# A sixth place for expert weights, and the fifth and sixth asked for ahead of the slot table

## What was changed

The fifth place is asked for once the rows of x and h2 are stored and turned, no longer behind the table's reads and the gathers. A sixth place (`gs`, `ds`; expert 14) is added and asked for next, ahead of the table's reads but for half of its down weights. Room for it comes from moving small tensors, and from two row buffers `xo` in place of four. After experts 14 and 15 the rotating places are shifted by two (`(u + 2) % ROUND`). The place of an expert's up weights is told spent (`up_spent`) behind the first chunk of the next expert's second half, where before it was the first turn of rows or the first half of down; the matmuls of a further group (`up_more`) move ahead of that half.

The core of the diff (left out: the moves of small tensors between regions):

```diff
...
@@ -307,6 +309,12 @@
         xg = [moe(f"xg{s}", [P, D]) for s in range(2)]
         xT = [moe(f"xT{s}", [P, KT, P]) for s in range(2)]
         ysb = [moe(f"ysb{s}", [P, D // 2]) for s in range(4)]
+        xo = [moe("xo0", [OVER, D])]
+        otoks = moe("otoks", [P, (MORE + 1) * NE], I32)
+        sixth = Region(K4, K5 - 49152)
+        gs = [sixth("gs0", [P, 2, KT // 2, F]), Region(K3, K4)("gs1", [P, 2, KT // 2, F])]
+        ds = [sixth(f"ds{c}", [P, D]) for c in range(2)]
+        xo.append(sixth("xo1", [OVER, D]))
 
         xf = Region(0, NT * D * 4)("xf", [P, NT, D])
         gfb = Region(gfb_at, gfb_at + 4096)("gfb", [P, D])
...
@@ -437,13 +442,14 @@
             sem("up_done"), sem("up_tanh"), sem("act_half"), sem("act_ready"), sem("act_turned"), sem("aT_ready"),
             sem("down_done"), sem("y_ready"))
         expert_done, moe_done, up_spent = sem("expert_done"), sem("moe_done"), sem("up_spent")
-        m_rows = [sem(f"more_rows{u}") for u in range(4)]
+        m_rows = [sem(f"more_rows{u}") for u in range(2)]
         m_otok, m_osid, m_pe, m_act, m_vec, m_out = (
             sem("more_" + n) for n in ("otok", "osid", "pe", "act", "vec", "out"))
         fin_added, fin_ready, fin_summed = sem("fin_added"), sem("fin_ready"), sem("fin_summed")
         wr_in, cleared = sem("wr_in"), sem("cleared")
         down_in, down_from = [consts_in, rows_in, small_in, s0_in], [16, 8 * 16, 4 * 16, H * 16]
         fifth_in, fifth_down_in, fifth_from = ident_in, g1_in, 16
+        sixth_in, sixth_down_in, sixth_from, sixth_down_from = wr_in, states_out, (1 + NG) * 16, 6 * 16
 
         block = ctx.enter_context(nc.Block())
 
@@ -637,32 +643,41 @@
             sp.wait_ge(wout_done, NT + 1)
             load_expert(3, 3)
 
-            sp.wait_ge(tab_written, 2 * NT * 16)
-            for s in range(2):
-                sp.wait_ge(h2_stored[s], 16 * ((NT + 1 - s) // 2))
-            sp.wait_ge(logits_done, NT)
-            for q in range(4):
-                sp.dma_start(oraw[q * OVER:(q + 1) * OVER], tab[CAP * NE:, :].rearrange("(g r e) o -> r g (e o)", r=OVER, e=NE)).then_inc(
-                    slots_in, 16)
-
             for i in range(NT):
                 sp.wait_ge(x_in[i], 2 * 16)
             sp.wait_ge(h2_turned, NT + 1)
-            for t in xg_in:
-                sp.wait_ge(t, 16)
-            fifth = ROUND * FIFTH + ROUND - 1
+            fifth, sixth = ROUND * FIFTH + ROUND - 1, ROUND * FIFTH + ROUND - 2
             for n in range(2):
                 sp.dma_start(gl[:, n], w_gu[n][fifth]).then_inc(fifth_in, 16)
             for c in range(2):
                 sp.dma_start(wl[c][:, :], w_down[fifth, :, c, :]).then_inc(fifth_down_in, 16)
+            for s in range(2):
+                sp.wait_ge(h2_stored[s], 16 * ((NT + 1 - s) // 2))
+            sp.wait_ge(logits_done, NT)
+
+            def load_sixth_down(c):
+                sp.dma_start(ds[c][:, :], w_down[sixth, :, c, :]).then_inc(sixth_down_in, 16)
+
+            for k in range(2):
+                for n in range(2):
+                    sp.dma_start(gs[k][:, n], w_gu[n][sixth, :, k * KT // 2:(k + 1) * KT // 2, :]).then_inc(sixth_in, 16)
+            load_sixth_down(0)
+            sp.wait_ge(tab_written, 2 * NT * 16)
+            load_sixth_down(1)
+            for q in range(4):
+                sp.dma_start(oraw[q * OVER:(q + 1) * OVER], tab[CAP * NE:, :].rearrange("(g r e) o -> r g (e o)", r=OVER, e=NE)).then_inc(
+                    slots_in, 16)
+
             with sp.Fori(1, FIFTH) as it:
                 for u in range(ROUND):
                     load_behind(ROUND * (it - 1) + u + 1, ROUND * it + u, u)
-            for u in range(ROUND - 1):
+            for u in range(2):
                 load_behind(ROUND * (FIFTH - 1) + u + 1, ROUND * FIFTH + u, u)
-            with sp.Fori(FIFTH + 1, ROUNDS) as it:
+            for u in range(ROUND):
+                load_behind(ROUND * (FIFTH - 1) + u + 3, ROUND * (FIFTH + 1) + u, (u + 2) % ROUND)
+            with sp.Fori(FIFTH + 2, ROUNDS) as it:
                 for u in range(ROUND):
-                    load_behind(ROUND * (it - 1) + u + 1, ROUND * it + u, u)
+                    load_behind(ROUND * (it - 1) + u + 1, ROUND * it + u, (u + 2) % ROUND)
             sp.wait_ge(expert_done, ROUND * (ROUNDS - 1))
             for i in range(NT):
                 n = rows(i)
@@ -1246,8 +1261,8 @@
                         set_rows(0, column)
                         save_more(pool.snap(groups_done[pool]))
                         group_done(pool)
-                    if not last:
-                        first_further(e + ROUND, column + 2, u)
+                    if not (last and u >= 2):
+                        first_further(e + 2, column + 1, u % 2)
 
             def gather_more(g, column, s):
 
@@ -1281,8 +1296,8 @@
             link(nc.gpsimd.tensor_copy(otoks[:, 0:MORE * NE], past))
             link(nc.gpsimd.tensor_scalar(osids[:, :], slot_of, 4.0, cst[:, C_QUARTER:C_QUARTER + 1], ALU.mult, ALU.add))
             pool.wait_ge(routed, NT + 1)
-            for u in range(ROUND):
-                first_further(u, u // 2 + u % 2 * (NE // 2), u)
+            for u in range(2):
+                first_further(u, u * (NE // 2), u)
             rounds(pool, pool_round)
             large_experts(pool, large_expert)
             for u in range(ROUND):
@@ -2307,20 +2322,23 @@
             keep_going(8)
 
             count_groups(pe, "pe")
-            slot_groups = [pe.alloc_register(f"slot_groups{u}") for u in range(ROUND)]
+            slot_groups = [pe.alloc_register(f"slot_groups{u}") for u in range(2)]
             for r in slot_groups:
                 pe.reg_mov(r, 0)
             pe.wait_ge(routed, NT + 1)
 
-            def slot(it, u):
-
-                return ROUND if u == ROUND - 1 and isinstance(it, int) and it == FIFTH else u
-
-            def up_weights(v):
-                return gl if v == ROUND else gu[v]
+            def slot(it, u, behind):
+
+                if isinstance(it, int) and it == FIFTH and u >= 2:
+                    return ROUND + u % 2
+                return (u + 2) % ROUND if behind else u
+
+            def up_weights(v, c, columns):
+                t, c = (gs[c // (KT // 2)], c % (KT // 2)) if v == ROUND else (gl if v == ROUND + 1 else gu[v], c)
+                return t[:, :, c, columns]
 
             def down_weights(v, c):
-                return wl[c][:, :] if v == ROUND else wd[v][:, c, :]
+                return ds[c][:, :] if v == ROUND else wl[c][:, :] if v == ROUND + 1 else wd[v][:, c, :]
 
             def halves(bank, left, right, steps, width, start=0, end=None):
                 for c in range(start, end or steps):
@@ -2330,22 +2348,14 @@
 
             def up(v, bank, left, start=0, end=None):
 
-                return halves(bank, left, lambda c, g: up_weights(v)[:, :, c, g * P:(g + 1) * P], KT, 2 * P, start, end)
+                return halves(bank, left, lambda c, g: up_weights(v, c, slice(g * P, (g + 1) * P)), KT, 2 * P, start, end)
 
             def loads(it, u, behind):
 
-                return it if u == ROUND - 1 and behind else it + 1
-
-            def down(v, bank, a, first_tells):
-
-                def part(start, end):
-                    return halves(bank, lambda c: a[:, c * CAP:(c + 1) * CAP], lambda c, g: down_weights(v, c)[:, g * 512:(g + 1) * 512],
-                                  2, 512, start, end)
-
-                first = part(0, 1)
-                if first_tells:
-                    first.then_inc(up_spent, 1)
-                return part(1, 2)
+                return it if u < 2 and behind else it + 1
+
+            def down(v, bank, a):
+                return halves(bank, lambda c: a[:, c * CAP:(c + 1) * CAP], lambda c, g: down_weights(v, c)[:, g * 512:(g + 1) * 512], 2, 512)
 
             def quarters(left, right, steps, width):
 
@@ -2355,16 +2365,19 @@
                 return last
 
             def pe_up(it, u, start, end, behind=False):
-                s, v = u // 2, slot(it, u)
+                s, v = u // 2, slot(it, u, behind)
                 if start == 0:
                     if v == ROUND:
+                        pe.wait_ge(sixth_in, sixth_from + 4 * 16)
+                    elif v == ROUND + 1:
                         pe.wait_ge(fifth_in, fifth_from + 2 * 16)
                     else:
-                        pe.wait_ge(weights_in[u], tiles_in[u] + 2 * 16 * loads(it, u, behind))
+                        pe.wait_ge(weights_in[v], tiles_in[v] + 2 * 16 * loads(it, u, behind))
                     pe.wait_ge(xT_ready, 2 * it + s + 1)
                 last = up(v, u % 2, lambda c: xT[s][:, c, u % 2 * CAP:(u % 2 + 1) * CAP], start, end)
                 if end == KT:
                     last.then_inc(up_done, 1)
+                return last
 
             def turn_rows(it, u):
                 j = 2 * it + u // 2 + 1
@@ -2373,8 +2386,6 @@
                 pe.wait_ge(xT_ready, j)
```

(47 more changed lines are left out.)

## The computation

```python
def hier_moe(h, w_group, w_router, w_gate, w_up, w_down):
    g_logits = jnp.einsum('btd,dg->btg', h, w_group)
    g_idx = jnp.argmax(g_logits, axis=-1)
    ...
    top_p, top_i = lax.top_k(e_prob, TOP_K)          # TOP_K = 2, of the 8 experts of the group
    ...
    gate = jnp.einsum('btd,edf->btef', h, w_gate)
    up = jnp.einsum('btd,edf->btef', h, w_up)
    act = jax.nn.silu(gate) * up * combine[..., None]
    return jnp.einsum('btef,efd->btd', act, w_down)

x = x + jnp.einsum('bte,ed->btd', y, w_out)           # end of the mixer
x = x + hier_moe(rms_norm(x, norm2_g), ...)
y = rms_norm(x, final_g)
```

## Where the time went without the edit

| what | value |
|---|---|
| time, median of 3 runs | 693.1 us (691.57 to 694.29) |
| span of the profiled execution | 690.2 us |
| TensorE busy | 629.0 us (91%) |
| VectorE, ScalarE, GpSimd busy | 332.0, 208.0, 129.3 us |
| moved over all queues | 150.80 MB, mean 218 GB/s |
| chain that ended last: PE, DMA, DVE | 67%, 14%, 11% |
| PE idle before the up and down matmuls (L2328), until a load of `w_up` landed | 18.2 us |
| loads of `w_gate`, `w_up`, `w_down` to the rotating places | 31 each, 1,024 KB each; 11.7, 16.9, 17.4 us to landing |

### Profiler output for the unedited kernel

How to read it: one execution, slowest core, us unless ns; L and a number is a source line. 1 busy time by engine, 2 the same in 40 slices (tenths; PEclk the granted TensorE clock), 3 DMA queues, 4 the chain that set the end, 5 groups by cost and what they waited for, 6 DMA issues and landing times.

```text
span 690.2 us, 12844 instructions
## 1 busy us (share of the span) xinstructions
PE 629.0 (91%) x4674; PEld 449.8 (65%) x4675; DVE 332.0 (48%) x701; ACT 208.0 (30%) x451; POOL 129.3 (19%) x226
## 2 busy tenths in 40 slices
PE   5998999999989989999999999887989998899875
PEld 4998998999979879864555655443445554455421
DVE  4658687979986285357555732111111111112137
ACT  6464366631454362251111211111111111111114
POOL 0010010200530010310111263222224224122110
PEclk9999999999999999799999799989999999989996
DMA  9332332234091000048911549999999999999946
GB/s 287 73 91 65 92 92 76 79 93 74 1 345 53 1 2 1 1 149 297 333 61 62 206 154 412 413 410 415 415 378 400 399 413 417 417 359 407 398 153 247
DMA packets 74805, 150.80 MB, mean 218 GB/s; under 512 B 14964, under 2 KB 51144, under 8 KB 66543
## 3 DMA queue, kind: packets, MB, share of 16 engines
q1 hardware_dynamic: 69167, 141.30, 55.3%
q0 software_dynamic: 5568, 8.54, 3.4%
HBM read 140.92 MB, written 18.20 MB: 231 GB/s over the span
## 4 chain that ended last, share of the span: by engine, by line
PE 67%; DMA 14%; DVE 11%; ACT 3%; issue 3%; SPq 0%; POOLq 0%; DVEq 0%; POOL 0%; ACTq 0%
PE ps L2328 18%; PE ps L1942 17%; DMA gu<-w_up 13%; PE ps L2159 7%; PE ps L2037 5%; PE ps L2280 2%; PE ps L2354 2%; DVE yT L1410 2%; PE ps L2031 1%; PE ps L2375 1%; PE ps L2249 1%; PE ps L2110 1%; PE ps L1891 1%; PE ps L2416 1%; DVE wlo L1316 1%
## 5 line engine op out<-in xcount | busy, mean ns | idle before, releaser
L2328 PE MATMUL ps<-gu,xT 128*64 128x256 f32 x992 | 130.1, 407 | 22.0 <-DMA gu<-w_up 18.2
L1942 PE MATMUL ps<-hhi,whi 128*128 128x256 f32 (+1 forms) x416 | 118.7, 285 | 3.6 <-DVE wlo L1316 1.9
L2328 PEld LDWEIGHTS ps<-gu,xT 128*64 128x64 f32 x992 | 72.0, 144 | 74.2 <-issue 29.7
L1942 PE MATMUL ps<-hlo,whi 128*128 128x256 f32 (+1 forms) x416 | 117.3, 282 | 0.0
L1942 PE MATMUL ps<-hhi,wlo 128*128 128x256 f32 (+1 forms) x416 | 117.2, 282 | 0.0
L1942 PEld LDWEIGHTS ps<-hhi,whi 128*128 128x128 f32 x416 | 78.3, 188 | 7.1 <-issue 3.6
L1803 DVE SCALAR_TENSOR_TENSOR gact<-gth,ps 128x128 f32<-128x128 f32 x32 | 9.2, 288 | 151.3 <-ACT gth L1048 151.3
L1942 PEld LDWEIGHTS ps<-hhi,wlo 128*128 128x128 f32 x416 | 78.4, 189 | 0.0
L1942 PEld LDWEIGHTS ps<-hlo,whi 128*128 128x128 f32 x416 | 78.2, 188 | 0.0
L1239 POOL DMA_INDIRECT expert_rows<-ysb,scur x32 | 33.0, 1031 | 143.8 <-DVE ysb L1838 142.9
L2328 PE MATMUL ps<-wd,aT 128*64 128x512 f32 x248 | 59.4, 600 | 0.4 <-ACT aT L1052 0.4
(11 more groups left out here) (414 smaller groups left out, 958.8 us busy)
## 6 DMA issues: line engine op xcount, KB each, us to landing
gu<-w_gate SPq DMA_DIRECT2D x31, 1024.0 KB, 11.7
gu<-w_up SPq DMA_DIRECT2D x31, 1024.0 KB, 16.9
wd<-w_down SPq DMA_DIRECT2D x31, 1024.0 KB, 17.4
wraw<-w_in SPq DMA_DIRECT2D x26, 512.0 KB, 3.8
wout<-w_out SPq DMA_DIRECT2D x1, 4096.0 KB
yk<-expert_rows SPq DMA_DIRECT2D x8, 512.0 KB, 6.6
x<-x_prompt SPq DMA_DIRECT2D x4, 512.0 KB, 6.8
s<-state_delta SPq DMA_DIRECT2D x4, 512.0 KB, 6.4
```

The costliest lines, as they stand in the source:

```text
L1942: last = mm(ps[:, 2 * (n % 2) + half, 0:hi - lo], weights[:, c, :], h[:, c, lo:hi], start=c == 0 and j == 0, stop=c == KT - 1 and j == len ...
L2328: last = mm(ps[g * CAP:(g + 1) * CAP, bank, 0:width], left(c), right(c, g), start=c == 0, stop=c == steps - 1)
```

## Expected

The transfer of expert weights was taken to bound the kernel where the change acts. 693.1 - 10 (idle stretch filled) + 4 (later start) = 687; predicted 687.5 us, range 682 to 695.

## On the chip

Change in run time: +1.0%.

The changed kernel takes 699.72 us (697.95 to 702.89, 4 runs) against 692.37 us for the kernel before on the same chip: a ratio of 1.0102, 95% interval 1.0062 to 1.0142. It is 1% slower. The profiled execution has a span of 696.2 us, where that of before had 690.2.

What follows compares the result with a forecast made beforehand.

Steps and rivals of the forecast that it cites:

- the row buffers, put at "under 1 us": Further groups: halving the row buffers and moving a place's release behind one matmul chunk would cost under 1 us.
- The gain from the idle stretch: From 398 us: loads for the fifth and sixth places fill 11 idle microseconds; the stream ends about 10 us earlier.
- the 11.4 and the 1.5 us: Weight stream: if nothing else moved, it would end about 11.4 - 1.5 = 10 us earlier.
- The later start: Experts' start at 404.4 us: first gather lands later in full queues, so experts and reload begin some 4 us later.
- The strongest way to the other side: Experts' start: gathers wait 9 to 11 us behind weights, reloads 12 us later, 696 us; slower by over 0.5%: 0.14.

## Afterwards

### Why the prediction was wrong

I predicted 687.5 us, within 682 to 695, with a chance of 0.14 that the change is slower by over 0.5%. The changed kernel takes 699.7 us, 1.0% more than the kernel before.

**The main cause: the row buffers, put at "under 1 us".** The step that failed is the one that said that halving the row buffers for further groups, with the new release of a place, costs under 1 us; no row and no working stood behind that figure. Halving them also cut how far ahead their rows are gathered, from four experts to two, while GpSimd issues the gather only behind the scatter of a result. TensorE waited 11.1 us for three such gathers. With four buffers again and all else of the change kept, the kernel took 685.5 us, 14.2 us less than the changed kernel. With the two buffers and the gather merely issued before that scatter it took 684.4 us, 15.3 us less. The kernel before with only this part of the change took 704.0 us, 10.7 us more. It was lateness: at the first of the three, the gather was issued 2.9 us before TensorE could have used its rows, and took 6.3 us to land; issued ahead of the scatter it had 8.2 us.

**What the waits cost besides their own length.** Behind each wait TensorE ran slow. The kernel after, in the 8 us from each of the three turns of the gathered rows (columns: busy PE, PEld, DVE, ACT, POOL, granted clock, DMA share, GB/s):

```profile
541.00:549.00 8.00, 7.94 (x92) 5.47 (x94) 0.00 (x0) 0.66 (x2) 0.18 (x1) 0.59 0.68 265
566.00:574.00 8.00, 7.84 (x96) 5.31 (x98) 0.00 (x0) 0.66 (x2) 0.00 (x0) 0.66 0.55 219
601.30:609.30 8.00, 7.92 (x104) 5.32 (x106) 0.00 (x0) 0.66 (x2) 1.29 (x3) 0.79 1.03 413
```

The kernel before, from its first two turns:

```profile
538.00:546.00 8.00, 7.01 (x110) 4.88 (x110) 1.26 (x3) 0.94 (x3) 1.21 (x2) 1.00 1.03 387
556.50:564.50 8.00, 8.00 (x114) 5.16 (x114) 1.71 (x5) 1.16 (x4) 1.20 (x2) 1.00 1.02 410
```

The mean of the granted clock is 0.59, 0.66 and 0.79 behind gaps of 3.4, 4.9 and 2.8 us: part of each stretch ran at the lower of the two levels, 1.2 GHz (0.5), and part at 2.4 GHz (1.00). From the turn of the rows to the down matmuls of the group, the changed kernel takes 11.8, 11.3 and 10.5 us; with the gather issued sooner each of the three takes 8.9. That makes about 2.9 + 2.4 + 1.6 = 7 us besides the 11.1, some 18 in all. The kernel lost less than that, 14.2 us against four buffers: with four buffers TensorE waited 2.5 us for weights behind 538 us, and in the changed kernel not at all. The rest, about 1 us, was not traced. The Trainium skill, page "TensorE: Matmul & The Clock Gate", section "HAM oscillation — how this bites in real kernels", describes the same pattern: a wait for a transfer between batches of matmuls lets the clock drop, and the next batch of matmuls starts at the lower clock. The trace agrees: behind the first wait 16 matmuls take 3.68 us that otherwise take 1.95.

**Nor did the DMA stream make up for it.** In the waits themselves the queues still had work (405, 370 and 402 GB/s), but the first two of the stretches behind them show a DMA share of 0.68 and 0.55. SyncE asks for the next weights only when TensorE has spent a place, so a TensorE that stands still or runs slow delays the requests as well. SyncE's issues around the first wait, kernel after:

```profile
538.05 0.38 SPq L599 DMA_DIRECT2D wd<-w_down  x1
549.63 0.33 SPq L596 DMA_DIRECT2D gu<-w_gate  x1
```

These are 11.6 us without a request; in the kernel before the same pause is 8.6 us (538.50 to 547.13). The stage was bound by the queues before and by TensorE after: from 540 to 680 us, loads of `w_up` make up 23.9% of the chain of work that ended last in the kernel before, and none of it in the changed one, where the late gathers have 13.4%.

**The gain from the idle stretch: right, and near its size.** The prediction filled the 11 idle microseconds, for 10 us less some 4 us of later start, 6 net. Filled they were (408 GB/s in place of 72). Where the 11.4 and the 1.5 us come from of which it made the 10 it does not say. Worked out from the traces, the change moved 3.7 MB more than the kernel before from 398 to 409 us, 9 us of the stream at 412 GB/s, and 1.4 MB less from 409 to 434 us: an estimate of 5.5 us net. With the row loss taken out, the rest of the change gave 7.8 us with four buffers (ratio 0.9897, 0.9865 to 0.993) and 9.0 us with two buffers and the gather issued sooner, against the 6 forecast. Asking for both places late, with four buffers, gave 692.8 us, no gain (ratio 0.9994, 0.996 to 1.0028). So the gain comes from filling the idle queues. How much of it the fifth place asked for early would give without a sixth was not run.

**The later start: right, and near its size.** The prediction gave 4 us for the first gather landing in full queues. The first gathers landed in 7.9 us (median of three) in place of 4.3, TensorE waited 2.4 us for the first, and the first up matmul came 2.9 us later. Behind that wait too the clock was lower (0.69 from 409.6 to 417.4 us), so the first 48 up matmuls took 7.70 us in place of 5.40, and their end came 5.2 us later; the first reload came 3.7 us later. The Trainium skill, page "DMA: Bandwidth & Descriptors", section "Queues, rings and completion order", has each DMA engine take turns between the queues by packets. The trace agrees, in that the first gather, issued at 399.56, had landed by 406.99, while the sixth place's gate and up weights, asked for from 392.29 on, landed only after 409 us.

**The strongest way to the other side: right in direction, wrong in cause.** It had the first gathers wait behind all the weights, with the experts starting late, at 696 us, and the reloads 12 us later. That didn't happen: the first reload came 3.7 us later. That 696 lies near the measured 699.7 is luck. A counter-case was sought where the diff was large, at the start, and not at the small change that touched every further group.

Left open: the earlier release of a place (behind the first chunk of the next expert's second half) and the moved up matmuls of a further group were not tried alone. They are inside the 7.8 us, and also in the kernel with both places asked for late, which gained nothing over the kernel before.

### What to carry to other kernels

When a buffer is taken from a ring, count the lead in time and not in places: from the instruction that issues the next transfer, through what stands ahead of it on its engine, to the user. Here, at the first miss, 2.9 us of lead were left against 6.3 us of landing, and the three misses, 11.1 us in all, cost about 7 us more in slow matmuls. Where room is short, first look whether the transfer can be issued sooner: with the two buffers and the gather moved ahead of one wait, the kernel had all the gain, 684.4 us.

Where a stream is already bound by its transfers, look for idle time in front of it before adding a buffer: here the two extra places were worth 7.3 us more with their requests made early than late, and with late requests the sixth place brought nothing.

### What the runs showed of the hardware

A gap of 2.8 us in TensorE's work was enough to be followed by 8 us at a mean granted clock of 0.79, where I would have priced the gap alone. The length of the gap does not decide it by itself. In the kernel before, a gap of 2.23 us was followed by 16 matmuls in 1.95 us, the time at the full clock, and a shorter one of 1.88 us by 16 in 3.68:

```profile
582.23 1.95 PE L2328 MATMUL ps<-gu,xT 128*64 128x256 f32 x16 [2.23 <-DMA gu<-w_up]
...
602.35 0.63 PE L2387 MATMUL ps<-cst,xo 32*128 32x32 f32 x2 [1.88 <-DVE yo L1817]
602.80 0.93 PE L2389 MATMUL ps<-cst,xo 32*128 32x32 f32 x7
603.66 3.68 PE L2328 MATMUL ps<-gu,xT 128*64 128x256 f32 x16
```

A third, of 2.26 us at 649.61 and behind the same 8 down matmuls as the first, was followed by 16 in 3.34 us.

A gather of rows took about twice its quiet time in queues full of weights (median 7.9 against 4.3 us), and not longer, though 5.8 MB for the fifth and sixth places had been asked for ahead of the first one.
